# Token-row squares on ScalarE, an earlier condition and an earlier weight split at the start of a hybrid transformer step

## The chip, the cores and the metric

One core of one Trainium2 chip runs the whole program. The metric is device time in microseconds of one execution; lower is better. The kernel before took 1471.04 us (median of three runs, 1470.63 to 1473.37).

## The reference

Two layers are applied to 384 tokens of width 1024: 256 latent tokens (`x_sample`) and 128 context tokens (`x_prompt`). Each token kind has its own conditioning vector (`c` and `c_ctx`). What the change touches is the beginning of a layer:

```python
mod = jax.nn.silu(cond) @ w_mod + b_mod            # 1024 -> 6 * 1024
sh1, sc1, g1, sh2, sc2, g2 = split(mod, 6)
h = x * rsqrt(mean(x * x, -1) + EPS) * g_mix * (1 + sc1) + sh1
qa, ka, va, qc, kc, vc, u, gb, gc, pv, gates = split(h @ w_in)
```

Behind it come a full attention, a gated short convolution, a windowed attention and a pooling branch, their gated merge, an output projection, and a SwiGLU feed-forward part with a second modulation. Outputs are both token sets and the context keys and values of each layer.

## The kernel before

Activations lie transposed: x is `[128, 8, 384]`, channels on partitions, tokens along the row. Every large product is made at nearly full precision out of three: weights and activations are split into a rounded high part and a low rest, and `product` (L761 to L765) issues low weights by high activations, high by low, and high by high into one PSUM bank of 384 columns. A *unit* is 128 output columns of a weight matrix (up to 8 chunks of 128 inputs, so 24 instructions of TensorE); a *slab* is the 1 MB of packed weights of two units. Units 0 and 1 are slab 0, units 2 and 3 slab 1.

A unit passes SyncE (two DMAs of half a slab, L697), ScalarE (`split`, L1078: the rounded copy `w_hi`), VectorE (`split`, L1329: `w_lo = raw - w_hi`) and TensorE. The order of work on each engine is written out by hand; engines meet only at semaphores, and each one executes its own list in order.

The change concerns what runs once, ahead of the loop over layers:

- **Loads.** SyncE's queue holds the constants, the two conditions (`c_raw`, L700 and L701), ten small vectors (`load_vector`, L580 to L602; the tenth is the sinks), then the modulation weights k0 and k1, weight slabs 0 and 1, and k2 to k7. ScalarE's queue holds the three token slabs `tok` (L1260), 512 KB each, with tokens on partitions.
- **x.** TensorE turns the tokens (L956, 24 transposes), VectorE copies them out of PSUM (L1638). ScalarE squares each of the eight chunks of x (L1270), GpSimd adds them up (L1737, L1740), and `statistics` (L812) sums over partitions with 12 small products.
- **Condition.** TensorE turns `c_raw` behind the tokens (L958), ScalarE makes tanh, VectorE builds `cond` (L1639 to L1647).
- **Vectors.** For each layer TensorE turns `vec_raw` (L963), VectorE copies it (L1651), TensorE permutes four gains by a product (L966), VectorE copies these (L1653). The two layers go one after the other through the same PSUM area.
- **Modulation.** Eight pieces of the first modulation (shift and scale of the first norm) are computed as k0 to k7, two at a time: `mod_matmul` (L834) into PSUM, a row copy by ScalarE (L1278), `mod_turn` (L840), four small operations by VectorE (`mod_columns`, L1420 and L1422), the gain (L1573). Behind each pair two chunks of the normed activations are made (L1581, L1586, L1241, L1334), and `three_units` multiplies these chunks with units 0, 1 and 2 at once, in banks 0 to 2.
- The mean square goes from VectorE (L1562) to GpSimd's power (L1777) and is spread by TensorE (`broadcast`, L825).

## Time and profile before

| | |
|---|---|
| profiled execution | 1470.59 us |
| its span, first to last instruction | 1468.8 us |
| median of three runs | 1471.04 us (1470.63 to 1473.37) |
| mean granted TensorE clock | 0.993 |
| busy: TensorE, VectorE, ScalarE, GpSimd | 98%, 59%, 40%, 12% |

Busy shares are of the span. The span is what the trace covers; the execution's own time is 1.8 us more. A time in the trace counts from the span's start. Rows of a DMA say how long after its issue its data had landed.

### The profile page before, as it was taken

How to read it: one execution, taken by the hardware profiler on the slowest of the kernel's cores; microseconds unless marked ns; L12 is line 12 of the kernel's file. 1: busy time of each engine (PE TensorE's matmuls, PEld its weight loads, DVE VectorE, ACT ScalarE, POOL GpSimd, SP SyncE). 2: the span in 40 equal slices, each digit the busy share in tenths (PEclk: the TensorE clock that was granted, in tenths of full speed). 3: DMA queues.
4: the chain of work that ended last, by engine and by line, in shares of the span. 5: the costliest groups of instructions: out<-in, count | busy, mean ns of one | idle time of the engine just before them, and what ended most of it. 6: DMA issues, size and time to landing. Idle time of an engine off the chain costs nothing.

```text
span 1468.8 us, 25970 instructions
## 1 busy us (share of the span) xinstructions
PE 1435.2 (98%) x9053; PEld 1376.1 (94%) x9053; DVE 873.0 (59%) x1609; ACT 591.6 (40%) x1082; POOL 179.0 (12%) x173
## 2 busy tenths in 40 slices
PE   5999999999999999999999999999999999999998
PEld 4899999998989999999988999999999989999998
DVE  4776666553454877777876766655444574545333
ACT  3544545442343533332344544554333353333322
POOL 2220020111222000000102211101131300000000
PEclk7999999999999999999999999999999999999999
DMA  9532123346566555546844321232343733433341
GB/s 346 189 122 88 58 87 96 107 154 234 193 224 229 194 179 190 195 157 212 282 139 131 122 87 58 93 110 87 108 151 117 257 105 127 142 114 101 107 133 49
DMA packets 68371, 215.69 MB, mean 147 GB/s; under 512 B 7896, under 2 KB 9240, under 8 KB 68120
## 3 DMA queue, kind: packets, MB, share of 16 engines
q1 hardware_dynamic: 55736, 168.50, 34.2%
q10 hardware_dynamic: 12096, 44.57, 8.7%
q8 instruction: 69, 1.13, 0.3%
q0 software_dynamic: 416, 1.05, 0.2%
q14 instruction: 54, 0.44, 0.1%
HBM read 211.98 MB, written 2.11 MB: 146 GB/s over the span
## 4 chain that ended last, share of the span: by engine, by line
PE 93%; DVE 2%; issue 2%; DMA 1%; ACT 1%; POOL 0%; ACTq 0%; DVEq 0%; POOLq 0%
PE bank L763 29%; PE bank L764 28%; PE bank L765 28%; PE tr L932 2%; PE sc L908 2%; PE tr L917 2%; DMA mod_w<-in_w_mod_pack 1%; PE sc L834 1%; PE tr L864 1%; DMA tok<-in_x_prompt 0%; DVE w_lo L1329 0%; DVE nx L1581 0%; PE bank L941 0%; ACT h_hi L1241 0%; PE bank L834 0%
## 5 line engine op out<-in xcount | busy, mean ns | idle before, releaser
L763 PE MATMUL bank<-h_hi,w_lo 128*128 128x384 f32 x1664 | 568.6, 342 | 10.2 <-DVE h_lo L1334 7.6
L765 PE MATMUL bank<-h_hi,w_hi 128*128 128x384 f32 x1664 | 558.1, 335 | 0.0
L764 PE MATMUL bank<-h_lo,w_hi 128*128 128x384 f32 x1664 | 558.1, 335 | 0.0
L1329 DVE TENSOR_TENSOR w_lo<-raw,w_hi 128x1024 fp32r<-128x1024 f32 (+3 forms) x352 | 384.0, 1092 | 284.0 <-ACT w_hi L1078 283.8
L1078 ACT CAST w_hi<-raw 128x1024 fp32r<-128x1024 f32 (+3 forms) x352 | 323.6, 922 | 126.2 <-PE bank L765 104.1
L763 PEld LDWEIGHTS bank<-h_hi,w_lo 128*128 128x128 f32 x1664 | 313.8, 189 | 22.9 <-issue 15.2
L764 PEld LDWEIGHTS bank<-h_lo,w_hi 128*128 128x128 f32 x1664 | 314.1, 189 | 0.0
L765 PEld LDWEIGHTS bank<-h_hi,w_hi 128*128 128x128 f32 x1664 | 313.8, 189 | 0.0
L763 PE MATMUL bank<-br_hi,w_lo 128*128 128x384 f32 x384 | 131.9, 343 | 1.5 <-DVE w_lo L1329 1.5
L765 PE MATMUL bank<-br_hi,w_hi 128*128 128x384 f32 x384 | 128.6, 335 | 0.0
L764 PE MATMUL bank<-br_lo,w_hi 128*128 128x384 f32 x384 | 128.4, 334 | 0.0
L765 PE MATMUL bank<-f_hi,w_hi 128*128 128x384 f32 x352 | 117.6, 334 | 0.0
L763 PE MATMUL bank<-f_hi,w_lo 128*128 128x384 f32 x352 | 117.6, 334 | 0.0
L764 PE MATMUL bank<-f_lo,w_hi 128*128 128x384 f32 x352 | 117.6, 334 | 0.0
L1773 POOL TENSOR_TENSOR merged<-merged,gate_t 128x384 f32<-128x384 f32 x48 | 69.6, 1458 | 385.8 <-DVE gate_t L1377 385.8
L1201 ACT ACTIVATE prob<-sc,st,q_rs 128x384 f32<-128x384 f32 (+1 forms) x96 | 56.6, 596 | 100.5 <-DVE st L1520 50.3
L1440 DVE SCALAR_TENSOR_TENSOR unread<-mod_t,cond_all 128x1024 bf16<-128x1024 f32 x68 | 85.3, 1254 | 1.2
L763 PEld LDWEIGHTS bank<-br_hi,w_lo 128*128 128x128 f32 x384 | 72.1, 188 | 6.8 <-issue 6.8
L1090 ACT ACTIVATE f_hi<-ff_f 128x384 f32 (+1 forms) x44 | 23.1, 526 | 137.0 <-DVE ff_f L1361 137.0
L764 PEld LDWEIGHTS bank<-br_lo,w_hi 128*128 128x128 f32 x384 | 72.2, 188 | 0.0
L765 PEld LDWEIGHTS bank<-br_hi,w_hi 128*128 128x128 f32 x384 | 72.1, 188 | 0.0
L763 PEld LDWEIGHTS bank<-f_hi,w_lo 128*128 128x128 f32 x352 | 66.1, 188 | 0.0
(191 smaller groups left out, 1295.2 us busy)
## 6 DMA issues: line engine op xcount, KB each, us to landing
raw<-in_w_pack SPq DMA_DIRECT2D x224, 512.0 KB, 4.5
mod_t<-in_w_mod_t ACTq DMA_DIRECT2D x34, 512.0 KB, 3.8
raw<-in_w_pack SPq DMA_DIRECT2D x64, 256.0 KB, 3.3
mod_w<-in_w_mod_pack ACTq DMA_DIRECT2D x32, 512.0 KB, 5.0
raw<-in_w_pack SPq DMA_DIRECT2D x32, 384.0 KB, 4.0
raw<-in_w_pack SPq DMA_DIRECT2D x32, 320.0 KB, 3.5
start_w<-in_w_mod_pack SPq DMA_DIRECT2D x12, 512.0 KB, 12.8
late_w<-in_w_mod_pack ACTq DMA_DIRECT2D x8, 512.0 KB, 12.1
```

The lines of the kernel that those rows point to most:

```text
L763: pe.matmul(out, w[1], r[0], start=start, stop=False)
L764: pe.matmul(out, w[0], r[1], start=False, stop=False)
L765: return pe.matmul(out, w[0], r[0], start=False, stop=stop)
L908: ins = pe.matmul(sc[:, g, nk * n:nk * n + nk], q_[a, 4 * m + c, P * t:P * t + P], k_[a, ks], start=r == 0, stop=r == 2)
L917: ins = pe.transpose(tr[:, g, P * b:P * b + P], prob[:, i % 2, g, P * b:P * b + P], ident)
L932: ins = pe.matmul(tr[64 * g:64 * g + 64, 0, to], vals[:, m, v, 64 * g:64 * g + 64], prob_t[:, i % 2, g, b + n, :], start=b == 0, stop=v == ...
L1078: act.copy(to, src).then_inc(hi_ready.sem, 1)
L1090: act.mul(f_hi[:, c, :].rearrange("p a t -> p (a t)"), ff_f[:, i % 2, :], 0.5).then_inc(ff_hi.sem, 1)
L1201: ins = act.activation(prob[:, i % 2, g, nk * n:nk * n + nk], sc[:, g, nk * n:nk * n + nk], ACT.Exp, scale=q_rs[:, 2 + 4 * m + c, r:r + 1] ...
L1329: dve.tensor_tensor(to, src, hi.bitcast(F32), ALU.subtract).then_inc(lo_ready.sem, 1)
L1440: dve.scalar_tensor_tensor(unread[:, :], mod_t[:, i % 2, :], 1.0, cond_all[:, c, :], ALU.mult, ALU.mult, accum_out=dot_sums[:, i % 2, c:c ...
L1773: pool.tensor_tensor(m, m, gate_t[:, d % 4, :], ALU.add).then_inc(merge_done.sem, 1)
```

## The change

1. ScalarE squares the tokens as they were loaded, each of the three slabs in one instruction with `accum_out`, scaled so that the sum over the row is the mean; the result has the form that VectorE's mean square wants. The squares of x, the sums on GpSimd and `statistics` are left out for the first norm (the others keep them). A square array `start_sq` takes the unread squares.
2. `c_raw` is turned, and `cond` built, ahead of the tokens; each token slab has its own semaphore.
3. SyncE loads four of the ten vectors; ScalarE loads the other six behind the tokens. Weight slab 0 is issued ahead of k0, slab 1 still ahead of k2.
4. The vectors are turned into the `sc` banks, both layers at once; the permutation products stand behind the products of k0 and k1, and k2 waits for their copies.
5. Units 0 and 1 are split before the first modulation's row copies (ScalarE) and columns (VectorE); unit 2 behind them.

```diff
         nf = place("nf", [P, 4, T], at=place.end)
+        start_sq = place("start_sq", [P, TT, D], at=Z)
         tok = place("tok", [P, TT, D], at=G)
...
         s_sum = [st[:, 52 + 4 * i:56 + 4 * i] for i in range(2)]
+        tok_sq = st[:, 72:72 + TT]
         s_sd, s_se, s_r = st[:, 60:64], st[:, 64:68], st[:, 68:72]
...
         vectors_in = signal("vectors_in", 0, step=16)
-        tok_in = signal("tok_in", 0, step=16)
+        tok_in = [signal(f"tok_in{t}", 0, step=16) for t in range(TT)]
         past_in = signal("past_in", 1, step=16 * 2)
...
             sp.dma_start(c_raw[DC:2 * DC, :], io["c_ctx"].rearrange("(k p) -> k p", p=P)).then_inc(loaded.sem, 16)
-            for k in range(10):
+            for k in range(4):
                 load_vector(sp, k)
+            slab(0, 0)
             for k in range(8):
                 if k == 2:
-                    slab(0, 0)
                     slab(0, 1)
...
             pe.nop().then_inc(unit_done.sem, RING)
+            pe.nop().then_inc(x_stat.sem, 1)
+
             pe.wait_ge(*loaded(0, 2))
-            pe.wait_ge(*tok_in(0, TT - 1))
+            pe.transpose(tr[:, 1, 0:2 * DC], c_raw[:, :], const[0:2 * DC, K_ID:K_ID + 2 * DC]).then_inc(turned.sem, 1)
+            for t in range(TT):
+                pe.wait_ge(*tok_in[t](0, 0))
             for k in range(DC):
...
                 ins.then_inc(turned.sem, 1)
-            pe.transpose(tr[:, 1, 0:2 * DC], c_raw[:, :], const[0:2 * DC, K_ID:K_ID + 2 * DC]).then_inc(turned.sem, 1)
             pe.wait_ge(*vectors_in(0, 9))
             for l in range(DEPTH):
-                if l:
-                    pe.wait_ge(*evicted(0, 2 * l - 1))
-                pe.transpose(tr[:, 0, P * l:P * l + NV], vec_raw[:, l, :], const[0:NV, K_ID:K_ID + NV])\
-                    .then_inc(turned.sem, 1)
-                pe.wait_ge(*evicted(0, 2 * l))
-                pe.matmul(tr[:, 0, 256 + 4 * l:256 + 4 * l + 4], const[:, K_PERM:K_PERM + P],
-                          vec_all[:, l, V_GAIN:V_GAIN + 4], start=True, stop=True).then_inc(turned.sem, 1)
-            pe.wait_ge(*evicted(0, 2 * DEPTH - 1))
+                pe.transpose(sc[:, l, 0:NV], vec_raw[:, l, :], const[0:NV, K_ID:K_ID + NV]).then_inc(turned.sem, 1)
             pe.wait_ge(*cond_ready(0, 1))
+            pe.wait_ge(*x_ready(0, -1))
             for j in range(4):
...
                         pe.wait_ge(*start_ready(0, k - 4))
+                    if k == 2:
+                        pe.wait_ge(*evicted(0, 2 * DEPTH - 1))
                     mod_matmul(start_bank[k % 4], start_slot(k), start_sum.sem)
+                if j == 0:
+                    for l in range(DEPTH):
+                        pe.wait_ge(*evicted(0, l))
+                        pe.matmul(sc[:, l, 256:256 + 4], const[:, K_PERM:K_PERM + P],
+                                  vec_all[:, l, V_GAIN:V_GAIN + 4], start=True, stop=True).then_inc(turned.sem, 1)
                 for k in (2 * j, 2 * j + 1):
...
                 if j == 0:
-                    statistics(0, 0)
                     broadcast(0, 0)
...
                 rows = io["x_sample"][0, P * t:P * t + P, :] if t < 2 else io["x_prompt"][0]
-                act.dma_start(tok[:, t, :], rows).then_inc(tok_in.sem, 16)
-            for k in range(DC):
-                if k == 4:
-                    act.wait_ge(*turned(0, DC))
-                    act.activation(cond_t[:, 0, :], tr[:, 1, 0:2 * DC], ACT.Tanh, scale=0.5).then_inc(cond_tanh.sem, 1)
-                    act.copy(cond_t[:, 1, :], tr[:, 1, 0:2 * DC]).then_inc(cond_tanh.sem, 1)
-                    act.activation(cond_sg[:, 0, :], c_raw[:, :], ACT.Tanh, scale=0.5).then_inc(cond_tanh.sem, 1)
-                act.wait_ge(*x_ready(0, k - 8))
-                if k >= 2:
-                    act.wait_ge(*x_summed(0, k - 2 - 7))
-                act.activation(x_sq[:, k % 2, :], x[:, k, :], ACT.Square).then_inc(x_squared.sem, 1)
+                act.dma_start(tok[:, t, :], rows).then_inc(tok_in[t].sem, 16)
+            for k in range(4, 10):
+                load_vector(act, k)
+            act.wait_ge(*turned(0, 0))
+            act.activation(cond_t[:, 0, :], tr[:, 1, 0:2 * DC], ACT.Tanh, scale=0.5).then_inc(cond_tanh.sem, 1)
+            act.copy(cond_t[:, 1, :], tr[:, 1, 0:2 * DC]).then_inc(cond_tanh.sem, 1)
+            act.activation(cond_sg[:, 0, :], c_raw[:, :], ACT.Tanh, scale=0.5).then_inc(cond_tanh.sem, 1)
+            for t in range(TT):
+                act.wait_ge(*tok_in[t](0, 0))
+                ins = act.activation(start_sq[:, t, :], tok[:, t, :], ACT.Square, scale=D ** -0.5,
+                                     accum_out=tok_sq[:, t:t + 1])
+            ins.then_inc(x_squared.sem, 8)
             def start(j):
...
                     act.copy(next_row[:, k % 2, :], start_bank[k % 4][:, 0:2 * P]).then_inc(start_row_ready.sem, 1)
+            split(0, 0)
+            split(0, 1)
             start(0)
-            for n in range(LOOKAHEAD):
-                split(0, n)
+            split(0, 2)
             norm(0, 0, start)
...
             dve.nop().then_inc(tail_ready.sem, 3)
-            for k in range(DC):
-                dve.wait_ge(*turned(0, k))
-                dve.tensor_copy(x[:, k, :], bank[:, k % RING, 0:T]).then_inc(x_ready.sem, 1)
             s = chain.made(dve.memset(cond[:, :, :], 0.0))
...
                 .then_inc(cond_row_ready.sem, 1)
+            for k in range(DC):
+                dve.wait_ge(*turned(0, 1 + k))
+                dve.tensor_copy(x[:, k, :], bank[:, k % RING, 0:T]).then_inc(x_ready.sem, 1)
             for l in range(DEPTH):
-                dve.wait_ge(*turned(0, 1 + DC + 2 * l))
-                dve.tensor_copy(vec_all[:, l, 0:NV], tr[:, 0, P * l:P * l + NV]).then_inc(evicted.sem, 1)
-                dve.wait_ge(*turned(0, 2 + DC + 2 * l))
-                dve.tensor_copy(vec_all[:, l, NV:NVX], tr[:, 0, 256 + 4 * l:256 + 4 * l + 4]).then_inc(evicted.sem, 1)
-            dve.wait_ge(*evicted(0, 2 * DEPTH - 1))
-            dve.wait_ge(*vectors_in(0, 9))
+                dve.wait_ge(*turned(0, 1 + DC + l))
+                dve.tensor_copy(vec_all[:, l, 0:NV], sc[:, l, 0:NV]).then_inc(evicted.sem, 1)
             def vectors(l, at):
...
                                 start_added(0, k), start_ready.sem)
+            dve.wait_ge(*x_squared(0, -1))
+            dve.tensor_scalar(x_ms, tok_sq, EPS, None, ALU.add).then_inc(x_ms_ready.sem, 1)
+            split(0, 0)
+            split(0, 1)
+            for l in range(DEPTH):
+                dve.wait_ge(*turned(0, 1 + DC + DEPTH + l))
+                dve.tensor_copy(vec_all[:, l, NV:NVX], sc[:, l, 256:256 + 4]).then_inc(evicted.sem, 1)
+            dve.wait_ge(*evicted(0, 2 * DEPTH - 1))
+            dve.wait_ge(*vectors_in(0, 9))
             vectors(0, 0)
             start(0)
-            mean_square(0, 0)
-            for n in range(LOOKAHEAD):
-                split(0, n)
+            split(0, 2)
             norm(0, 0, start)
...
             pool.wait_ge(*chain.made(pool.memset(exponent[:, :], -0.5)))
-            for k in range(DC):
-                add_square(0, k - 8)
+            pool.nop().then_inc(x_summed.sem, 7)
             rms(0, 0)
```

## Rows read from the trace of the kernel before

**Rows 1.** The page: engines' shares of the chain that ended last.

```profile
PE 93%; DVE 2%; issue 2%; DMA 1%; ACT 1%; POOL 0%; ACTq 0%; DVEq 0%; POOLq 0%
```

**Rows 2.** Chain of waits, 0 to 130 us: start us, us, what.

```profile
1.82 6.15 DMA tok<-in_x_prompt
...
13.46 0.27 DVE cond L1639
...
17.71 1.93 PE bank L834 x16
19.64 1.71 PE tr L834 x16
...
21.84 0.44 PE tr L840 x2
...
23.71 2.87 DVE w_lo L1329 x3
...
29.66 0.66 PE bank L763
...
45.87 1.91 PE sc L834 x32
```

**Rows 3.** Windows: stretch, length, engines' busy time, granted clock, DMA share, GB/s.

```profile
7.25:8.25 1.00, 0.15 (x1) 0.18 (x2) 0.00 (x0) 0.00 (x0) 0.00 (x0) 1.00 0.06 9
8.25:43.75 35.50, 24.98 (x179) 18.68 (x180) 20.25 (x55) 13.19 (x28) 7.75 (x7) 0.76 1.01 389
```

**Rows 4.** DMA queues, 4 to 5 us: packets, MB, share of 16 engines.

```profile
q10 hardware_dynamic: 110, 0.41, 100.2%
q1 hardware_dynamic: 7, 0.00, 1.8%
```

**Rows 5.** Timeline of SyncE's queue: start us, us, engine, line, operation.

```profile
3.67 0.33 SPq L594 DMA_DIRECT2D vec_raw<-in_pool_scale  x1
...
7.25 1.85 SPq L669 DMA_DIRECT2D start_w<-in_w_mod_pack  x4
```

**Rows 6.** Issues and landings: start_w (first 4; all 12), raw (first 4), mod_w.

```profile
L669 SPq DMA_DIRECT2D start_w<-in_w_mod_pack x4: 421/433/437, 7.2 to 8.7; - x4
...
DMA to landing us min/median/max: 4.5/5.7/7.6
...
L669 SPq DMA_DIRECT2D start_w<-in_w_mod_pack x12: 370/442/1052, 7.2 to 22.3; - x12
...
DMA to landing us min/median/max: 4.5/12.8/15.2
...
L697 SPq DMA_DIRECT2D raw<-in_w_pack x4: 435/586/665, 9.1 to 11.1; - x4
...
DMA to landing us min/median/max: 8.4/9.9/11.1
...
DMA to landing us min/median/max: 14.5/15.9/16.8
```

**Rows 7.** Timeline of VectorE, TensorE and ScalarE, 0 to 70 us.

```profile
14.99 0.23 DVE L1651 COPY vec_all<-tr 128x84 f32<-128x84 f32 x1
15.27 0.59 PE L966 MATMUL tr<-vec_all,const 128*128 128x4 f32 x2 [2.44 <-DVE vec_all L1651]
...
17.68 0.58 DVE L1659 COPY vec<-vec_all 128x88 f32<-128x88 f32 x1
...
21.68 2.94 ACT L1078 CAST w_hi<-raw 128x1024 fp32r<-128x1024 f32 x3
...
21.91 0.17 DVE L1420 TENSOR_REDUCE mod_sums<-bank 128x4 f32<-128x16 f32 x1 [3.44 <-PE bank L840]
...
27.03 0.15 DVE L1573 SCALAR_TENSOR_TENSOR gain<-modc,vec 128x4 f32<-128x4 f32 x1
```

**Rows 8.** Windows of TensorE: stretch, length, busy, granted clock, DMA share, GB/s.

```profile
35.00:35.25 0.25, 0.25 (x3) 0.68 1.03 422
```

**Rows 9.** Waits of TensorE, 120 us to the end: total us, times, longest.

```profile
PE sc L834 <- DMA mod_w<-in_w_mod_pack: 0.4, 2, 0.3
```

## The prediction

> **What bounds the kernel now.** I read first the engine shares of the chain of waits on the page: TensorE is 93% of it [rows 1], so a change elsewhere pays only where TensorE stands idle or runs slowly. The diff touches only what lies ahead of the loop over layers, so I read next the chain of waits of the first microseconds [rows 2]. The reader is to see that nothing of it is weight product until 29.66 us: the last token slab lands at 7.97 (1.82 + 6.15), the copies of x end at 13.46, the first two modulation units run from 17.71 to 21.35, VectorE makes the low parts of three weight units from 23.71, and the first product starts at 29.66. From there the chain is TensorE's. The sum is therefore the start time of that first product. Last I read the DMA side, since whatever is pulled ahead in time may meet data that isn't there: the engines' busy share by stretch [rows 3], who is served while two queues are loaded [rows 4], and the issue and landing of each weight piece [rows 5, 6].
>
> **The DMA order, which I expect to become the limit.** SyncE issues its fifth vector at 3.67 and its first modulation slab at 7.25 [rows 5]; six vectors lie between. They move to ScalarE's queue behind the tokens, so SyncE is free 3.6 us sooner. It uses that for weight slab 0, and only then come units k0 and k1 of the modulation and weight slab 1. Before, the order was k0, k1, slab 0, slab 1. The DMA engines are at 0.06 for the one microsecond 7.25 to 8.25, and full from 8.25 to 43.75 at 389 GB/s [rows 3]. So the earlier issue fills that gap, 1.0 us, and not 3.6: until about 7.2 the engines are the tokens'. A slab of 1.05 MB takes 1.05 / 0.389 = 2.7 us. The last half of k1 was issued at 8.7 and took 7.6, so it landed at 16.3; the last half of slab 1 was issued at 11.1 and took 11.1, so it landed at 22.2 [rows 6]. After: k1 at 16.3 - 1.0 + 2.7 = 18.0, k0 2.7 before it at 15.3, slab 1 (the same bytes ahead of it as before) at 22.2 - 1.0 = 21.2. Bounds: if slab 0 flows at the full rate right behind the tokens, without the slow ramp seen after 8.25, k1 is there at 16.4 and slab 1 at 19.1; if nothing of the gap is won, k1 is there at 19.0 and slab 1 at 22.2.
>
> Do the tokens suffer from slab 0, which is now issued at about 3.7, before they are in? From 4 to 5 us the tokens' queue q10 had 100.2% of the engines' time and q1 1.8% [rows 4], although most of q1's vectors were already issued. What was issued first went first, so I take 0. The other end: slab 0's bytes would flow from about 4.7 (one microsecond behind the issue, as at 7.25 to 8.25), the tokens' last bytes come at about 7.1, and at half the engines these 2.4 us become 4.8; the tokens would be in at 10.4.
>
> **VectorE's and TensorE's parts.** The condition's transpose, tanh and VectorE's work on it (13.46 to about 15.0) go ahead of the tokens, into time when both engines waited for the tokens: 1.5 us leave the path. The two transposes of the vectors no longer alternate with the two permutation products and their copies (14.99 to 17.65 [rows 7]): both transposes go into sc behind the tokens, and only two copies of 0.25 stay. So TensorE is ready for k0 at 13.5 instead of 17.7. The statistics by 12 small products and ScalarE's squares of x with GpSimd's sums disappear; ScalarE instead squares three token rows of 1024 with a sum. I take a cast of the same width, 2.94 us for three [rows 7], and as ends 2.5 and 4.5 us with the read-out of the sum; it starts as the tokens land and is over by 12 us, while VectorE wants it at 14. It costs nothing while it stays under 5.5 us; above that each microsecond delays the splits, not yet the path. GpSimd's power and TensorE's broadcast of it, in front of which the old chain had the statistics, now lie beside the splits.
>
> **The sum.** Copies of x end at 13.5; vector copies and the mean 0.7, low parts of units 0 and 1 2.3 (1.15 each; three took 23.71 to 27.03 [rows 2, 7]): VectorE has done this by 16.5 and waits. TensorE runs k0 at 15.3, stops for data, and starts k1 at 18.0. A pair of units takes 1.93 + 1.71 = 3.64 at the half clock and 1.91 at full clock (45.87 [rows 2]). After the stop I take the half clock, 1.8 for k1 alone: 19.8. The two permutation products 0.6 [rows 7]: 20.4. Their copies 0.2, the vectors' copy and sink 0.8, the four column operations 0.8 [rows 7]: 22.2. The two turns (0.95 before) end at 21.35 beside this. Meanwhile slab 1 is there at 21.2, ScalarE casts unit 2 in 1.0: 22.2. Two chains meet there. The low part of unit 2 is 1.15: 23.4. From the gain (27.03 [rows 7]) to the first product (29.66 [rows 2]) are 2.63, unchanged: 26.0. That is 3.6 us sooner than 29.66.
>
> What waits behind the new places: on ScalarE both row copies of k0 and k1 stand behind casts 0 and 1, which end by about 15 if slab 0 is in at 12.7; harmless, since k0's result is there only at 16.3. The cast of unit 2 now stands behind both row copies, and h_hi behind it. On VectorE the permutation copies, vectors and columns stand behind low parts 0 and 1; that is 2.3 us which k1's landing covers, and which would count in full if k1 came 4 us sooner. On TensorE k0 stands behind all ten vectors.
>
> **Behind the first product.** The first 18 products ran at the half clock; it rose at 35.1 [rows 8], 5.4 us after they began, at a cost of half of that, 2.7 us. TensorE again stands still for some four microseconds before them, so I take the same cost. After the start of k0 (17.71) the clock took only 3.8 us to rise, so 1.1 us may be gained or, taken evenly, lost. Unit k7 lands at 22.3 + 15.2 = 37.5 and is used from about 46.8 [rows 2, 6]; with products 3.6 us sooner and data 1.0 sooner it keeps over 6 us. No later wait is touched, so the whole 3.6 us should reach the end.
>
> The profiled execution took 1470.59 us around its span of 1468.8; less 3.6 it is 1467.0. The runs' median is 0.45 above the profiled one, so I say 1467.4.
>
> **The rivals.** (a) The stream is dense from the tokens on: k1 at 16.4 at full clock ends 17.4, permutations 17.7, VectorE's 1.8 of work 19.5, slab 1 at 19.1 cast by 20.1, low part 21.3, first product 23.9: 5.8 us sooner, 1465.2. For it: engines at 1.01 over the whole full stretch [rows 3]. Against it: after 8.25 the first pieces came slowly.
> (b) Nothing of the gap is won: slab 1 at 22.2, cast 23.2, low part 24.4, first product 27.0: 2.6 us sooner, 1468.4. For it: the small vectors, now in the other queue, still have to pass.
> (c) The start is won but not kept, or the clock takes it back: 1471.0. Against it: behind the tokens TensorE waited for a transfer for 0.4 us in the whole run [rows 9], so there is no later meeting place that would take the gain.
> (d) Slower: k0 waits for ten vectors, six of them now issued last by ScalarE, from 2.3 (its third token DMA starts at 1.82) for the 3.5 us that they took on SyncE (3.67 to 7.2), so up to 5.8. If the engines leave that queue behind SyncE's megabytes as long as they left mod_w, 16.8 us at most [rows 6], the vectors are in at 22.6; transposes 0.6, both units at half clock 3.6, permutations 0.6, copies, vectors and columns 1.9, low part 1.15, then 2.63: first product at 33.1, 3.4 us later than before, 1474.4. It decides from a landing later than 17.4 on (then k0 pushes k1 beyond its data) and costs one for one; break-even is near 19.2. For it: q1's small packets starved at 4 to 5 us [rows 4]. Against it: these vectors are issued before most of the megabytes, and what was issued first went first.
>
> The Trainium skill, DMA: Bandwidth & Descriptors, section Queues, rings and completion order, says that each DMA engine serves its queues in turn, packet by packet. Rows 4 don't show that: one queue had nearly all. By that rule the tokens would be 2.4 us late (copies of x end at 15.9, still covered by k1's landing, so the sum would stay 26.0, though the best case of rival (a) would shrink), and the vectors would come right behind the tokens, so that (d) had no chance at all. As the rows speak otherwise, I leave (d) its chance.
>
> **Numbers.** My forecast 0.53, (a) 0.20, (b) 0.15, (c) 0.06, (d) 0.06. The forecast's own range is 1466.0 to 1468.8 with the clock's 1.1 and the landings' part; over all cases 1464.9 to 1470.4. A change of 0.2% (2.9 us) is about what a measurement can tell from none: the border is 1468.1. The forecast lies across it, with about four fifths below: 0.42, with (a) 0.62 for faster. (b), (c) and the rest of the forecast are 0.32 for the same, (d) 0.06 for slower.
>
> **What would show it.** In the profile after: first product near 26.0; the gap in DMA at 7.25 gone; a stop of TensorE between k0 and k1 that ends with start_w's landing near 18.0; the last low part just behind ScalarE's cast, and that just behind slab 1's landing near 21.2; tokens in at 8.0; half clock in the first products until some five microseconds after their start. It is wrong if k1 isn't waited for (then the DMA estimate), if the splits are on the path (then the order of slabs doesn't matter), or if the first product comes 3.6 us sooner and the span doesn't follow.

## The result and the profile after

The changed kernel took 1463.43 us (median of five runs, 1463.35 to 1464.63), the kernel before, on the same chip, 1470.69 us (five runs, 1469.73 to 1473.37). The ratio is 0.9952, with a 95% interval of 0.9941 to 0.9964. The change is worth 7 us; I had forecast 1467.4 with a range down to 1464.9. The direction was right; the gain came out twice as large as I had said, and the time lies outside the range. Run again later, the same kernel took 1465.21 us (six runs) against 1471.48 for the kernel before (eleven runs; ratio 0.9956, 0.9944 to 0.9968).

The profiled execution took 1463.47 us around a span of 1461.8 us, 7.0 less than before. The shares of the chain say no more than before that TensorE is the bound:

```profile
PE 94%; issue 2%; DVE 1%; DMA 1%; ACT 1%; SPq 0%; POOL 0%; DVEq 0%; POOLq 0%; ACTq 0%
```

The chain of waits of the changed kernel from the start (start us, us, what) answers to [rows 2]:

```profile
7.04 0.55 SPq L699
7.63 11.50 DMA raw<-in_w_pack
19.16 1.05 ACT w_hi L1083
20.27 1.10 issue
21.57 0.56 DVE nx L1588
...
23.30 0.57 DVE h_lo L1341
24.01 0.66 PE bank L765
...
29.43 1.91 PE sc L836 x32
...
53.10 0.56 PE tr L866 x6
```

Before, the chain went through the last token slab, the turning of the tokens, the condition, the vectors, k0 and k1, and three low parts, up to a first product at 29.66. Now it is one transfer (the last half of slab 1, issued at 7.63, landed at 19.13), one cast, and VectorE's way from there to h_lo; the first product is at 24.01, 5.65 us sooner. Of all that the change moved only the order of loads and unit 2's split are still on the chain.

TensorE of the changed kernel up to that product (start us, us, line, operation, and in brackets the idle time before it and what ended it) answers to [rows 7]:

```profile
8.39 4.28 PE L962 MATMUL bank<-const,tok 128*128 128x128 f32 x24 [1.70 <-DMA tok<-in_x_prompt]
12.52 0.32 PE L966 MATMUL sc<-const,vec_raw 84*128 84x84 f32 x2
14.14 1.07 PE L836 MATMUL bank<-start_w,cond 128*32 128x256 f32 x16 [1.30 <-DMA start_w<-in_w_mod_pack]
16.61 1.07 PE L836 MATMUL tr<-start_w,cond 128*32 128x256 f32 x16 [1.41 <-DMA start_w<-in_w_mod_pack]
24.01 0.66 PE L765 MATMUL bank<-h_hi,w_lo 128*128 128x384 f32 x1 [4.34 <-DVE h_lo L1341]
```

k0 and k1 wait for their data, but run at full clock (1.07 us each, where k0 alone took 1.93 before). Then VectorE and ScalarE:

```profile
13.97 2.35 DVE L1336 TENSOR_TENSOR w_lo<-raw,w_hi 128x1024 fp32r<-128x1024 f32 x2
18.45 0.21 DVE L1662 COPY vec<-vec_all 128x88 f32<-128x88 f32 x1
20.23 1.22 DVE L1336 TENSOR_TENSOR w_lo<-raw,w_hi 128x1024 fp32r<-128x1024 f32 x1 [0.68 <-ACT w_hi L1083]
21.38 0.15 DVE L1580 SCALAR_TENSOR_TENSOR gain<-modc,vec 128x4 f32<-128x4 f32 x1
```

```profile
7.83 1.04 ACT L1274 ACTIVATE start_sq<-tok 128x1024 f32<-128x1024 f32 x1
19.16 1.04 ACT L1083 CAST w_hi<-raw 128x1024 fp32r<-128x1024 f32 x1 [1.04 <-DMA raw<-in_w_pack]
```

The squares cost what I had taken for them (three of 1.04 and a read of about 0.2 each, over by 11.0) and nobody waits for them. Units 0 and 1 are split by 16.3. Unit 2's cast waits for slab 1 and VectorE waits 0.68 us for the cast.

The windows say where the data came from. Before (columns as in [rows 3]), the three microseconds behind the gap, and five later ones:

```profile
8.00:9.00 1.00, 0.90 (x5) 0.93 (x6) 0.00 (x0) 0.00 (x0) 0.00 (x0) 1.00 0.57 166
9.00:10.00 1.00, 1.00 (x6) 1.00 (x6) 0.90 (x2) 0.39 (x1) 0.00 (x0) 1.00 0.92 213
10.00:11.00 1.00, 1.00 (x7) 1.00 (x6) 0.84 (x3) 0.66 (x2) 0.05 (x1) 1.00 0.94 328
14.00:19.00 5.00, 2.88 (x20) 1.78 (x24) 2.54 (x9) 1.82 (x4) 3.77 (x4) 0.57 1.00 344
```

The same stretches of the changed kernel, with the microsecond ahead of them:

```profile
7.00:8.00 1.00, 0.00 (x0) 0.00 (x0) 0.20 (x2) 0.99 (x5) 0.00 (x0) 1.00 0.99 289
8.00:9.00 1.00, 0.60 (x3) 0.64 (x4) 0.40 (x3) 1.00 (x3) 0.00 (x0) 1.00 0.90 276
9.00:10.00 1.00, 1.00 (x7) 1.00 (x6) 0.61 (x2) 1.00 (x3) 0.00 (x0) 1.00 1.04 420
10.00:11.00 1.00, 1.00 (x7) 1.00 (x6) 0.92 (x2) 1.00 (x2) 0.00 (x0) 1.00 1.01 387
14.00:19.00 5.00, 3.46 (x41) 2.31 (x42) 3.12 (x8) 0.74 (x2) 1.77 (x1) 0.93 1.03 419
```

From 7 to 8 us before moved 45 GB/s (0.17 of the engines' time), so the empty place is worth 0.24 MB. But from 8 to 11 before moved 0.71 MB where after moved 1.08, and from 14 to 19 before ran at 344 GB/s, after at 419, each time, from 9 us on, with the engines marked busy. These three are 0.24, 0.37 and 0.38 MB. At 0.42 MB per us they are 0.6, 0.9 and 0.9 us, which is 2.4 of the 3.1 us by which slab 1 landed sooner (22.2 to 19.1). The queues' sums agree: 5.46 MB moved by 19.1 us before, 6.45 after. The other 0.7 is 0.3 MB less that came in front of slab 1's end (6.75 MB had moved when it landed before).

Behind the first product three more gains add up: the half clock lasted from 18.3 to 28.5, 4.5 us into the products and not 5.4, so k2 starts 6.1 us sooner (29.43 against 35.55), the loop's first statistics 6.5 sooner (53.10 against 59.56), and TensorE's wait of 0.4 us for mod_w [rows 9] with its sequels is gone: from 480 us to the end it is 7.0.

### The profile page after: what moved, and what is told of

Read it like the earlier page. It is cut to its first block, busy times and chain, and to the rows that moved or that the text cites. A ratio compares the mean times of both kernels' runs of the same rounds, so it can differ in the third digit from the quotient of the medians.

```text
span 1461.8 us, 25929 instructions
## 1 busy us (share of the span) xinstructions
PE 1430.2 (98%) x9041; PEld 1373.2 (94%) x9041; DVE 871.3 (60%) x1609; ACT 591.2 (40%) x1080; POOL 173.3 (12%) x167
## 4 chain that ended last, share of the span: by engine, by line
PE 94%; issue 2%; DVE 1%; DMA 1%; ACT 1%; SPq 0%; POOL 0%; DVEq 0%; POOLq 0%; ACTq 0%
PE bank L765 29%; PE bank L767 28%; PE bank L766 28%; PE tr L934 2%; PE sc L910 2%; PE tr L919 2%; PE sc L836 1%; PE tr L866 1%; DMA raw<-in_w_pack 1%; DVE nx L1588 0%; PE bank L943 0%; ACT h_hi L1246 0%; DVE nf L1593 0%; PE sc L842 0%; ACT w_hi L1083 0%
## 5 line engine op out<-in xcount | busy, mean ns | idle before, releaser
L765 PEld LDWEIGHTS bank<-h_hi,w_lo 128*128 128x128 f32 x1664 | 313.7, 189 | 23.9 <-issue 16.4
```

Source lines behind the costliest of these rows:

```text
L765: pe.matmul(out, w[1], r[0], start=start, stop=False)
```

## The experiments

**How they are read.** A median moves with its chip and the hour (the same changed kernel: 1463.43 and 1465.21), so a time is compared by its ratio to the kernel before on the same chip. Below two or three tenths of a per cent the profile decides: the start of the first product, of k2, and of the first statistics of the loop (L866; L864 before, L867 in a5) can be read to 0.1 us. They come from one execution each, and the landings differ by themselves: the nine kernels whose loads are the same code (the changed one, z1, a3, a4, a6, a8, a9, w1, w2) landed slab 1 between 19.0 and 20.3. In the table k2 and the statistics are read from the chain of waits.

| kernel | slab 1 landed | first product | k2 | statistics | median | ratio (interval) |
|---|---|---|---|---|---|---|
| before | 22.2 | 29.66 | 35.55 | 59.56 | 1470.69 | |
| changed | 19.1 | 24.01 | 29.43 | 53.10 | 1463.43 | 0.9952 (0.9941 to 0.9964) |
| a1 vectors all on SyncE | 21.1 | 26.53 | 31.21 | 54.89 | 1466.41 | 0.9970 (0.9958 to 0.9981) |
| a2 order of slabs as before | 20.0 | 25.86 | 31.40 | 55.11 | 1465.23 | 0.9965 (0.9950 to 0.9979) |
| a3 squares as before | 19.0 | 28.20 | 34.30 | 58.00 | 1468.96 | 0.9988 (0.9979 to 0.9998) |
| a4 splits behind start | 20.1 | 27.04 | 32.89 | 56.58 | 1465.72 | 0.9965 (0.9951 to 0.9979) |
| b1 before, six vectors on ScalarE | 19.6 | 31.11 | 35.85 | 59.52 | 1471.68 | 0.9999 (0.9990 to 1.0009) |
| a5 changed, late issue | 20.2 | 25.04 | 30.25 | 53.92 | 1465.49 | 0.9963 (0.9949 to 0.9977) |
| w1 12 fillers | 19.6 | 24.52 | 27.90 | 51.57 | 1463.62 | 0.9951 (0.9935 to 0.9968) |
| w2 9 fillers | 19.2 | 24.22 | 27.60 | 51.27 | 1462.92 | 0.9948 (0.9932 to 0.9965) |
| z1 changed, again | 19.6 | 24.44 | 29.80 | 53.50 | 1465.21 | 0.9956 (0.9944 to 0.9968) |
| a6 condition late | 20.3 | 25.13 | 30.76 | 54.47 | 1465.75 | 0.9958 (0.9943 to 0.9973) |
| a8 gain first | 19.6 | 23.27 | 29.18 | 52.87 | 1462.72 | 0.9944 (0.9933 to 0.9956) |
| a9 gain first, 7 fillers | 19.7 | 23.39 | 27.28 | 50.99 | 1462.81 | 0.9946 (0.9933 to 0.9959) |

### The loads: a1, a2, b1, a5

a1 puts the six vectors back on SyncE's queue, in front of slab 0:

```diff
-            for k in range(4):
+            for k in range(10):
                 load_vector(sp, k)
             slab(0, 0)
...
-            for k in range(4, 10):
-                load_vector(act, k)
```

> The changed kernel, but all ten small vectors are loaded by SyncE ahead of slab 0 again. Theory (the DMA stream): the changed kernel won its extra 2 us because the slabs' stream follows the tokens without a gap. Slab 1 lands near 22 instead of 19.1, k1 near 19 instead of 16.5, first product near 27 instead of 24.0, time 1466 to 1467. Rival (the engines' shortened chain alone did it): landings move but the first product stays near 24, time 1463.4.

Slab 0 was issued at 7.28, slab 1 landed at 21.1, k0 waited 2.9 us (16.14) and both units ran at half clock (1.93 us each). The first product came 2.5 us later than in the changed kernel; here k1, which landed at 18.6 and ran at half clock, ends the chain in front of it. The windows of a1 show the slow start that before has, too:

```profile
8.00:9.00 1.00, 0.55 (x3) 0.58 (x4) 0.00 (x0) 1.00 (x3) 0.00 (x0) 1.00 0.97 60
9.00:10.00 1.00, 1.00 (x7) 1.00 (x6) 0.56 (x1) 1.00 (x4) 0.00 (x0) 1.00 0.67 115
10.00:11.00 1.00, 1.00 (x6) 1.00 (x5) 0.91 (x2) 0.17 (x2) 0.00 (x0) 1.00 0.84 274
```

Read the last two columns together: 97% of the engines' time for 60 GB/s. SyncE's queue in that microsecond (packets, MB, share):

```profile
DMA packets 130, 0.06 MB, mean 60 GB/s; under 512 B 117, under 2 KB 117, under 8 KB 130
q1 hardware_dynamic: 130, 0.06, 97.1%
```

117 of the 130 packets are smaller than 512 bytes, yet they don't fill the time. In a5, the next kernel, the small and the large packets stand in different queues. Its half microsecond from 7.75 to 8.25 (first ScalarE's queue, then SyncE's):

```profile
q10 hardware_dynamic: 50, 0.00, 5.4%
q1 hardware_dynamic: 7, 0.03, 94.5%
```

The 50 small packets took 0.01 us each, the seven of 4 KB 1.1 us each. At these prices the 117 small ones of a1 took about 1 of the 15.5 us of engine time, and its 13 large ones about 1.1 us each. When the stream is full a packet takes 0.15 us (changed kernel, 9 to 10 us: 111 packets, 102.4%). So what is slow at first are the first large packets of the weights. In the changed kernel, whose weights begin to flow beside the last of the tokens, SyncE's packets took 0.19 us from 8 to 9 (76 packets, 89.2%); in before, where k0 comes first, they took 0.26 from 9 to 10 (57 packets, 91.6%), and the engines stood idle for part of the time until 9 (share 0.57). Why the first packets are slow isn't known.

a5 leaves the vectors where the change put them and only holds SyncE's slab 0 back until the second token slab is in:

```diff
                 load_vector(sp, k)
+            sp.wait_ge(*tok_in[1](0, 0))
             slab(0, 0)
```

> The changed kernel, but SyncE waits for the second token slab (in at 6.2) ahead of slab 0, so slab 0 is issued near 6.3 instead of 3.7, with the vectors still on ScalarE. Theory (until 7.2 the engines are the tokens', so the issue's time buys nothing, the queue's contents do): slab 1 lands within 0.5 us of 19.1, first product 24.0 to 24.5, time 1463.4 to 1464. Rival (the 3.6 us of earlier issue are what counts): slab 1 near 21.5, first product near 26.4, time near 1466.

Slab 0 was issued at 6.28 and slab 1 landed at 20.2, 1.0 us later than in the changed kernel and 1.0 sooner than in a1. The first product (25.04) lies between the two as well. Against the changed kernel this decides nothing: other kernels with the changed kernel's loads landed slab 1 as late as 20.3. Against a1 it says something, since the distance from slab 0's issue to slab 1's landing is the same (13.9 and 13.8 us) and the first large packets are as slow: the six vectors in SyncE's queue cost the time that their issue takes, and these two profiles show no cost of their packets.

a2 restores the order k0, k1, slab 0, slab 1:

```diff
-            slab(0, 0)
             for k in range(8):
                 if k == 2:
+                    slab(0, 0)
                     slab(0, 1)
```

> The changed kernel, but k0 and k1 are issued ahead of slab 0, as before the change. Theory (slab 1's landing and the splits set the end, k1's wait doesn't): TensorE no longer waits for k0 and k1, yet ScalarE waits for slab 0 near 16.7 with both row copies behind it, the low parts end near 20, and the first product comes near 25.4, 1.4 us later than 24.0; time 1464.8. Rival (TensorE's two waits for start_w, 2.7 us together, are the path): first product up to 2.5 us sooner, time near 1461.

k0 and k1 then wait for no data (14.45 and 15.30). Yet the first product is 1.85 us later, since slab 0 landed only at 17.4: ScalarE stood 6.2 us in front of cast 0, which ran at 17.45, and both row copies stand behind it (19.35). The waits of TensorE for start_w that the change brought in (1.3 and 1.4 us) cost nothing; what they bought is on ScalarE.

b1 is the kernel before with nothing but the six vectors moved (the `load_vector` lines of the change alone).

> The kernel before, with one edit: six of the ten small vectors are loaded by ScalarE behind the tokens. Theory (small packets ahead of the slabs in one queue held the stream back from 7.2 to 10.5): k1 lands near 13.9 instead of 16.3 and slab 1 near 19.3 instead of 22.2, while the first product stays within 0.5 us of 29.66, as no engine waited for these data there; time 1470.5. Rival (what the changed kernel won is the earlier data alone): first product 2 us or more sooner, time under 1468.5.

The data came 2.6 us sooner (slab 1 at 19.6) and the time didn't move (0.9999): in that kernel the chain goes through the tokens and VectorE [rows 2], and the data had waited for it. The expectation for the first product missed, though: it came at 31.11 and not within 0.5 us of 29.66. TensorE's turning of the tokens took 5.4 us there (4.4 before), and why isn't known; k2 (35.85 against 35.55) and the statistics (59.52 against 59.56) have little or nothing left of it, as the clock rose at 34.1 and not at 35.1. Its windows from 14 to 19 us show 418 GB/s with GpSimd busy 3.93 of 5 us, so GpSimd's sums are not what held before at 344 there; with the old squares in a3 it was 414. What did hold it is open.

### The work ahead of the first product: a3, a4, a6

a3 brings back ScalarE's squares of x, GpSimd's sums and `statistics` (GpSimd's and ScalarE's part of the edit):

```diff
-            pool.nop().then_inc(x_summed.sem, 7)
+            for k in range(DC):
+                add_square(0, k - 8)
...
-            for t in range(TT):
-                act.wait_ge(*tok_in[t](0, 0))
-                ins = act.activation(start_sq[:, t, :], tok[:, t, :], ACT.Square, scale=D ** -0.5,
-                                     accum_out=tok_sq[:, t:t + 1])
-            ins.then_inc(x_squared.sem, 8)
+            for k in range(DC):
+                act.wait_ge(*x_ready(0, k - 8))
+                if k >= 2:
+                    act.wait_ge(*x_summed(0, k - 2 - 7))
+                act.activation(x_sq[:, k % 2, :], x[:, k, :], ACT.Square).then_inc(x_squared.sem, 1)
```

> The changed kernel, but with the old route of the first mean square: ScalarE squares x in eight chunks, GpSimd adds them up, TensorE's 12 small products behind the first turns. Theory: GpSimd's sums end near 18.5, the statistics near 20.5, GpSimd's power near 22.4, the broadcast near 23.2, the first product near 25.7; time near 1465.1. Rival (the squares are hidden in either form): first product stays at 24.0, time 1463.4. Third theory (GpSimd's work beside the loads slows the DMA engines, which moved 344 GB/s from 14 to 19 us before the change and 419 after it, at the same busy share): GB/s from 14 to 18 falls to about 350 and slab 1 lands 0.5 to 1 us later than 19.1.

It cost 4.2 us at the first product, far more than I expected. ScalarE's timeline in a3:

```profile
17.05 0.52 ACT L1276 ACTIVATE x_sq<-x 128x384 f32<-128x384 f32 x1 [0.62 <-POOL x_acc L1749]
17.48 1.98 ACT L1083 CAST w_hi<-raw 128x1024 fp32r<-128x1024 f32 x2
19.36 0.36 ACT L1284 COPY next_row<-bank 128x256 f32<-128x256 f32 x1
```

Each square but the first two waits for GpSimd to have added an earlier one; the last is at 17.05, the casts end at 19.5, and the row copies of k0 and k1, wanted at 17, are behind them. And TensorE's end of it:

```profile
20.33 0.28 PE L819 MATMUL tr<-const,x_acc 128*128 128x1 f32 x2
24.75 0.90 PE L827 MATMUL tr<-const,st 128*128 128x128 f32 x3 [2.11 <-POOL st L1786]
```

Statistics, mean square, GpSimd's power and the broadcast then stand in a row up to 25.6. I had costed this part at nothing, since in the changed kernel it has cover; without it, it is the longest chain. Parts 1 and 5 depend on each other: the early splits are only possible because the squares are over by 11.0.

a4 puts the splits of units 0 and 1 back behind the first modulation (ScalarE's list; VectorE's is changed alike):

```diff
-            split(0, 0)
-            split(0, 1)
             start(0)
+            split(0, 0)
+            split(0, 1)
             split(0, 2)
             norm(0, 0, start)
```

> The changed kernel, but units 0, 1 and 2 are all split behind the first row copies (ScalarE) and the first columns (VectorE), as before the change. Theory: the three casts run from 18.1 to 21.1, the three low parts from 19.5 to 22.9, the first product comes near 25.4, time near 1464.8. Rival (slab 1's landing covers it): 24.0 and 1463.4.

The three casts ran from 19.56 to 22.5, the low parts from 21.0 to 24.4, the first product was at 27.04, 3.0 us later, k2 3.5. But the casts start 1.5 us later than expected (18.1), and that isn't the splits' doing:

```profile
17.55 1.67 PE L836 MATMUL tr<-start_w,cond 128*32 128x256 f32 x16 [0.75 <-DMA start_w<-in_w_mod_pack]
```

k1's data came 0.9 us later than in the changed kernel, k0 had waited 2.0 us, and both ran mostly at the half clock; so the second row copy, which stands in front of the casts, came at 19.29 and not at 17.75. Half of the 3.0 us belongs to the data and the clock of this profile, and some 1.5 to the place of the splits (expected: 1.4).

a6 turns `c_raw` behind the tokens and builds the condition behind the copies of x (TensorE's part of the edit):

```diff
-            pe.transpose(tr[:, 1, 0:2 * DC], c_raw[:, :], const[0:2 * DC, K_ID:K_ID + 2 * DC]).then_inc(turned.sem, 1)
             for t in range(TT):
                 pe.wait_ge(*tok_in[t](0, 0))
...
+            pe.transpose(tr[:, 1, 0:2 * DC], c_raw[:, :], const[0:2 * DC, K_ID:K_ID + 2 * DC]).then_inc(turned.sem, 1)
             pe.wait_ge(*vectors_in(0, 9))
```

> Part 2 undone alone: c_raw is turned behind the tokens, ScalarE's tanh stands behind the squares, VectorE builds cond behind the copies of x. Theory of the prediction: 1.5 us of VectorE's work come back onto the path to k0. Taken by the landings that the changed kernel showed: cond done at about 15.1, k0 15.1 to 16.2, k1 lands at 16.5 and starts at 16.6 as now; VectorE's low parts 0 and 1 end at 17.6 instead of 16.3, still ahead of the permutation copies (18.0). So first product 24.0 to 24.2 and 1463.4 to 1463.7: moving the condition gained nothing once the others were made, because k1's landing covers it. Rival: it counts in full, first product 25.5, 1464.9. A third: the wait in front of k0 takes the clock, k0 1.8 long, k1 from 17.0, first product 24.5 to 25.5.

Against its neighbour z1 the first product is 0.7 us later, the statistics 1.0, and the ratio is the same (0.9958 and 0.9956). k0 waited for `cond` (14.83), ran at full clock, and was done long before k1's data:

```profile
14.83 1.07 PE L836 MATMUL bank<-start_w,cond 128*32 128x256 f32 x16 [0.94 <-DVE cond L1651]
17.63 1.07 PE L836 MATMUL tr<-start_w,cond 128*32 128x256 f32 x16 [1.74 <-DMA start_w<-in_w_mod_pack]
```

So the earlier condition is hidden, as the expectation had it. What is late here is the data: k1 at 17.6 against 17.0 in z1, slab 1 at 20.3 against 19.6, although the issue differed by 0.1 us (7.60, 7.52). Why the transfers differ by 0.6 us isn't known; z1 and the first profile of the same code differ by 0.4 to 0.5.

### TensorE's clock: w1, w2

Unread products of constants keep TensorE going: one ahead of k0, three between k0 and k1, and eight (w1) or five (w2) behind the broadcast.

```diff
                 for k in (2 * j, 2 * j + 1):
+                    for _ in range({0: 1, 1: 3}.get(k, 0)):
+                        pe.matmul(bank[:, 0, 0:NK_FIRST], ident, const[:, 0:NK_FIRST], start=True, stop=True)
...
                     broadcast(0, 0)
+                    for _ in range(8):
+                        pe.matmul(bank[:, 0, 0:NK_FIRST], ident, const[:, 0:NK_FIRST], start=True, stop=True)
                     three_units(0, N_Q, lambda k: h_ready(0, k), range(2))
```

> The changed kernel with 12 extra products of a constant (260 columns, result unread) that only keep TensorE busy: one ahead of k0, three between k0 and k1, eight behind the broadcast, where it stood still from 19.7 to 24.0. Theory (the clock costs the first 18 products 2.3 us and falls since TensorE idles): granted clock 1.00 through them, 3.1 us for them instead of 5.4, time near 1461.2. Rival (the fillers end late because they run at half clock): first product late by up to 3 us, time 1463 to 1466.

> The same with five instead of eight fillers behind the broadcast. Theory: if the clock is still full there, they end near 22.0, and it may fall again ahead of 24.0; then time between 1461.2 and 1463.4. If the clock is half there, these five end near 24 and the time is better than with eight.

The clock did what was expected. The changed kernel, and then w1, over the stretch of the first products:

```profile
18.50:19.00 0.50, 0.50 (x4) 0.50 (x3) 0.43 (x3) 0.00 (x0) 0.00 (x0) 0.50 1.06 434
28.50:29.00 0.50, 0.50 (x5) 0.50 (x4) 0.00 (x0) 0.00 (x0) 0.00 (x0) 1.00 1.11 426
```

```profile
18.00:30.00 12.00, 10.54 (x83) 8.35 (x79) 5.97 (x18) 3.93 (x8) 0.00 (x0) 1.00 1.03 412
```

From the first product to k2 it is 3.4 us and no longer 5.4, and k2 started 1.5 (w1) and 1.8 us (w2) sooner; in w1 the first product itself was 0.5 later, as slab 1 landed at 19.6. The time of the theory, 1461.2, isn't in the medians: their ratios are 0.9951 and 0.9948 against 0.9952, with intervals of some plus and minus 2.4 us, in which 1.5 us can't be told. In w2 a wait of 1.1 us for mod_w is back that the changed kernel lacks: part of the gain ran into the later transfers. In w1 there is no such wait and its profiled execution is 1.7 us below that of the changed kernel (1461.77), but its other runs are not (1463.37 to 1464.11).

### What is left of the path: a8, a9

In the changed kernel the sums of the modulation are there at 19.55, yet the gain is made at 21.38, behind unit 2's low part. a8 makes gain, nx and nf of chunk 0 first, then the low part, then h_lo:

```diff
             start(0)
-            split(0, 2)
             norm(0, 0, start)
...
+                    if start and d == 1:
+                        split(0, 2)
+                        low(0)
                     if d < DC:
                         normed(d)
-                    if d and (which or d % 2 or d == DC):
+                    if not (start and d == 1) and d and (which or d % 2 or d == DC):
                         low(d - 1)
```

> One thing beyond the change: VectorE makes the gain and the first chunk's nx and nf (19.6 to 20.95) ahead of unit 2's low part, which the cast of slab 1 delays to 20.23, and h_lo of chunk 0 right behind the low part. Low part 20.95 to 22.1, h_lo 22.7, first product 22.8: 1.2 us sooner than 24.0. If the order on VectorE is what is left of the path: 1462.2 in the median. Rival: the later modulation waits or the clock's slow stretch take it back (each moved by up to 1 us between the kernels so far): 1463.4.

First product at 23.27, 1.2 sooner than in its neighbour z1, as expected (the landings were as late as there), and 1462.72 us, ratio 0.9944: the lowest median of all, though its interval overlaps with that of z1. The chain of a8:

```profile
6.59 10.46 DMA start_w<-in_w_mod_pack
17.09 1.07 PE tr L836 x16
18.16 0.55 PE sc L981 x4
...
20.27 0.56 DVE nx L1588
20.86 0.67 DVE nf L1593 x2
```

Slab 1 no longer ends it; k1's landing does, through the permutation and the columns. That is rival (a)'s other branch, next in line.

> The kernel just named with seven unread products of constants (1 ahead of k0, 3 between k0 and k1, 3 behind the broadcast), so that TensorE stands still for less long ahead of the first product. Clock theory: granted clock 1.0 through the first 18 products, which take 3.1 us instead of 5.4, so k2 starts at 26.2 and the span is 3 us shorter than the changed kernel's at that place: 1460.5. Rival, as seen with the two filler kernels before: later waits for mod_w (0.5 to 1.1 us) and the idle of the first modulation's data take most of it: 1462.

With seven fillers k2 starts at 27.28 (29.18 in a8) and the statistics at 50.99 (52.87), 1.9 us won; the median is 1462.81, nothing won. Here the profile says where it went. By 752 us a9 is still 1.2 ahead (750.93 against 752.17; the rest is a wait of 0.6 for mod_w), and by 921 it is 0.4 behind (921.64 against 921.20). Between lies the step from the first layer to the second, where the clock falls a second time. First a8, then a9:

```profile
755.00:760.00 5.00, 5.00 (x22) 5.00 (x21) 4.82 (x14) 2.34 (x5) 0.00 (x0) 0.66 0.00 0
770.00:775.00 5.00, 3.81 (x22) 3.82 (x23) 1.49 (x2) 2.76 (x5) 0.00 (x0) 1.00 0.52 180
```

```profile
765.00:775.00 10.00, 7.33 (x35) 7.02 (x34) 5.36 (x11) 4.83 (x8) 0.57 (x1) 0.83 0.47 150
```

In a8 the half clock falls on 755 to 760, where VectorE is busy 4.82 of 5 us and TensorE follows it: it costs nothing. In a9, as in before, the changed kernel, z1, a6, w1 and w2, some 3.3 us of half clock lie between 765 and 785 (w2 has both). From 752 (the last L842 there) to 921 (the last L943; before: 759.45 to 930.14) it is 170.6 to 171.0 us in twelve of the fourteen profiles; a8 takes 169.0, and a3, where the clock stayed full, 169.4 (757.34 to 926.79). So this fall costs some 1.5 us or nothing, by where it falls. Which of the two a kernel meets was seen in one profile each and not steered.

## Why the prediction was right or wrong

**Right.** That the sum is the start of the first product and that its gain reaches the end; that the squares, the condition, the statistics and the power leave the path; that TensorE stops between k0 and k1 for start_w; that the last low part stands just behind the cast, and this just behind slab 1; tokens in at 8.3 (8.0 forecast), low parts 0 and 1 done at 16.3 (16.5). Rival (d) cost nothing, but its mechanism was at work. The vectors' packets in ScalarE's queue (q10) did come late, beside SyncE's megabytes. From 10 to 11 us (packets, MB, share):

```profile
q10 hardware_dynamic: 88, 0.01, 6.0%
```

Another 49 of them followed until 12, some 6 us after the last issue. TensorE turned the vectors at 12.52, right behind the tokens, so it stayed hidden by little.

**Wrong: the landings.** The step is "So the earlier issue fills that gap, 1.0 us, and not 3.6". Both ends stood in the text, and the true one was that of rival (a): I gave k1 18.0 and slab 1 21.2 with 16.4 and 19.1 as the dense bound, and measured 16.6 and 19.1. The term for the earlier issue was too small: 3.1 us at slab 1's landing and not 1.0. I had counted only the empty microsecond of [rows 3] (0.6 us of it real) and taken the rest of the stretch as full from its mean, 389 GB/s, and its busy share, 1.01. The microseconds one by one (above) show 166, 213 and 328 GB/s behind the gap, another 0.9 us, and 344 GB/s from 14 to 19, also 0.9 (its cause is open); the last 0.7 are bytes that no longer came in front. The slow ramp leaves when the weights begin to flow beside the tokens: a1, with the vectors in front again, got 60 GB/s from 8 to 9 and landed slab 1 2.0 us later. The busy share doesn't show it, because it is the time that packets took: a 4 KB packet of 1.1 us fills an engine as well as seven of 0.15. I had seen the ramp, called it a reason against rival (a), and not asked what it consisted of.

That the start, 24.01, fell within 0.1 us of rival (a)'s 23.9 is partly luck. The stream wasn't dense throughout (289 and 276 GB/s from 7 to 9), and the same code in z1 landed slab 1 at 19.6 and started at 24.44; a6, with the same loads, landed it at 20.3. All of these are still sooner than my 21.2.

The Trainium skill, DMA: Bandwidth & Descriptors, section Queues, rings and completion order, has the engines serve their queues in turn, packet by packet, where a packet holds several descriptors. The trace after neither shows nor refutes it. From 4 to 5 us, with SyncE's vectors and slab 0 issued by 4.13, it has 118 packets of ScalarE's queue and 16 of SyncE's (104.1% and 1.6% of the time), but it doesn't say whether SyncE's queue had more to give just then. From 6 to 7 it had:

```profile
q10 hardware_dynamic: 100, 0.30, 78.2%
q1 hardware_dynamic: 137, 0.08, 27.9%
```

What was wrong in the estimate of 2.4 us for the tokens is the time at which slab 0's bytes flow. They were issued at 3.74 and were to flow from 4.7; SyncE's queue moved 0.08 MB from 6 to 7, most of it still vectors, and 0.26 MB from 7 to 8, when the tokens were all but in. The tokens lost 0.3 us.

**Wrong: the clock of k0 and k1.** "After the stop I take the half clock, 1.8 for k1 alone": with stops of 1.3 and 1.4 us the clock stayed full and each took 1.07. In a1, where k0 waited 2.9 us, both took 1.93; in a4 and a5, with waits of 2.0 and 2.3, they took 1.6 to 1.8. As slab 1's landing ended the chain, this was off it, but the other branch was sooner by it: columns at 19.55 and not 22.2. The vectors' copy, 0.58 in [rows 7], took 0.21 at its new place.

**The sum.** The product came at 24.01, not at 26.0: 2.0 us. The distance from gain to product, 2.63, was right (21.38 to 24.01). Then the clock, taken as the same, rose 4.5 us into the products, k2 was 6.1 sooner than before where the product was 5.65, and the statistics 6.5: 0.8 us. The mod_w waits that fell away and what follows them: 0.5. Last, I added 0.45 for the distance between a profiled time and the median, which the changed kernel did not show in its first five runs (1463.47 and 1463.43). 2.0 + 0.8 + 0.5 + 0.45 is 3.8 of the 4.0 us by which 1467.4 missed. The whole of "Behind the first product" was a forecast of zero from bounds of plus and minus 1.1, and it fell on one side.

**Wrong: the worth of the parts.** I costed the parts apart, and 1.5 us for the condition. One at a time undone, they are worth at the first product: squares 4.2, splits 1.5 (3.0 in the profile), vectors' queue 2.5, order of slabs 1.85, condition 0.7 or less, each with up to 1 us of doubt from the landings. That is some 10 us for a gain of 5.65; and the vectors' queue alone, added to the kernel before, is worth nothing. Several chains end within a few us of each other, and each part takes one of them away.

## What to carry to other kernels

Read a queue that is to start sooner by the microsecond, with the GB/s beside the busy share, and divide the share by the packets; a mean over the full stretch hides a slow ramp that leaves with the earlier issue. Before a difference of a microsecond in one profile is put down to an edit, look how far profiles of the same code differ. Where several chains meet, cost a change as the latest of the chains that remain, and expect that one part of it alone brings nothing while its absence costs in full. When data is the last to arrive, put in front of it on each engine whatever doesn't need it, as a8 does with the gain; and before spending effort on a stall of a microsecond or two, look whether a later stage with its own stop (here the clock's fall at the layer step) takes it back.

## What the runs showed of the hardware

- Packets of under 512 bytes took some 0.01 us of a DMA engine (a5, 7.75 to 8.25 us), packets of 4 KB 0.15 when the stream was full (changed kernel, 9 to 10), and the first ones of the weights 1.1 in a1 and a5, where the weights began to flow when the tokens had ended.
- A queue's order of issue isn't the time at which its bytes flow: slab 0, issued at 3.74, flowed from about 7 us on (SyncE's queue: 0.08 MB from 6 to 7, 0.26 from 7 to 8), behind the small vectors of its queue; the vectors in ScalarE's queue, the last issued at 5.7, still had 88 packets from 10 to 11 and 49 from 11 to 12.
- TensorE's clock stayed at 1.00 through stops of 1.3 and 1.4 us with 1.07 us of work between (in a6 of 0.9 and 1.7), k0 ran mostly or wholly at the half clock behind waits of 2.0 (a4), 2.3 (a5) and 2.9 us (a1), and the clock was at 0.50 (1.2 GHz) from about 18.3 us on in the changed kernel, while it was turning, permuting and then waiting. Unread products in the stops held it at 2.4 GHz (w1, w2, a9).
- The same code in another execution: slab 1 landed 0.5 us later (19.6 and 19.1; 19.0 to 20.3 over nine kernels with the same loads), and the stores at the end took 1.5 us longer (span less start of the last transposes: 8.9 and 7.4 us). Of 1463.6 against 1461.8 us of span that is nearly all.
